# A hybrid conv and stick-breaking-attention layer on one core: banks, slab order and turning in the opening

**Profile.** One profiled execution on the slowest core, in us unless ns is written; L12 is line 12 of the kernel. 1 busy time (PEld: TensorE's weight loads), 2 busy tenths in 40 slices (PEclk: granted clock), 3 DMA queues, 4 the chain that ended last, 5 costly groups with the idle time before them and its releaser, 6 DMA issues. The chain is left out here.

```text
span 2834.8 us, 37422 instructions
## 1 busy us (share of the span) xinstructions
PE 2706.6 (95%) x13872; PEld 2273.7 (80%) x13872; DVE 1672.9 (59%) x2653; ACT 1069.4 (38%) x2144; POOL 453.2 (16%) x460
## 2 busy tenths in 40 slices
PE   7878789999999899999999999999999999999999
PEld 6756677788888788778888797778888887898998
DVE  6986776657773468357775357736888842212222
ACT  4333523456552212345554212244666630221221
POOL 2211210012220011022322002102333310000000
PEclk9999899999999999999999999999999999999999
DMA  9695597777777658465554846854455456353542
GB/s 315 236 342 180 166 357 261 288 254 272 273 264 299 243 197 278 174 246 182 179 185 163 315 166 207 268 208 154 139 189 188 144 178 256 138 204 134 195 162 93
DMA packets 262047, 616.19 MB, mean 217 GB/s; under 512 B 23217, under 2 KB 159409, under 8 KB 213741
## 3 DMA queue, kind: packets, MB, share of 16 engines
q1 hardware_dynamic: 261869, 613.80, 60.8%
HBM read 444.79 MB, written 168.94 MB: 217 GB/s over the span
## 5 line engine op out<-in xcount | busy, mean ns | idle before, releaser
L1973 PE MATMUL ps<-h2T_hi,w_s 128*128 128x512 f32 (+1 forms) x1280 | 465.1, 363 | 7.8 <-DMA w_s<-w_scratch 3.7
L1142 POOL TENSOR_TENSOR beta<-beta,stay 128x512 f32<-128x512 f32 (+3 forms) x328 | 312.9, 954 | 906.6 <-DVE stay L1819 870.6
L1975 PE MATMUL ps<-h2T_hi,w_s 128*128 128x512 f32 (+1 forms) x1280 | 453.8, 355 | 0.0
L1974 PE MATMUL ps<-h2T_lo,w_s 128*128 128x512 f32 (+1 forms) x1280 | 453.7, 354 | 0.0
L1889 DVE TENSOR_TENSOR resid<-ps,resid 128x512 f32<-128x512 f32 x256 | 174.7, 688 | 261.2 <-PE ps L2231 260.6
L1414 ACT ACTIVATE stay<-ps 128x512 f32<-128x512 f32 (+3 forms) x328 | 174.8, 533 | 370.5 <-PE ps L2169 215.2
L2229 PE MATMUL ps<-w_s,hid_hi 128*128 128x512 f32 x768 | 308.5, 402 | 0.0
L2230 PE MATMUL ps<-w_s,hid_lo 128*128 128x512 f32 x768 | 299.9, 390 | 0.0
L2231 PE MATMUL ps<-w_s,hid_hi 128*128 128x512 f32 x768 | 299.8, 390 | 0.0
L1489 ACT ACTIVATE ps<-ps 128x512 f32<-128x512 f32 (+1 forms) x160 | 81.3, 508 | 558.0 <-PE ps L1975 558.0
L1973 PEld LDWEIGHTS ps<-h2T_hi,w_s 128*128 128x128 f32 x1280 | 242.8, 190 | 39.6 <-DMA w_s<-w_scratch 3.8
(11 more groups left out here) (211 smaller groups left out, 5208.6 us busy)
## 6 DMA issues: line engine op xcount, KB each, us to landing
w_s<-w_scratch SPq DMA_DIRECT2D x282, 1024.0 KB, 7.9
w_scratch<-w_s SPq DMA_DIRECT2D x94, 1024.0 KB, 8.9
w_raw<-in_w_ff SPq DMA_DIRECT2D x64, 512.0 KB, 5.5
a_k<-k_scratch SPq DMA_DIRECT2D x80, 256.0 KB, 3.9
a_v<-v_scratch SPq DMA_DIRECT2D x80, 256.0 KB, 4.1
a_q<-q_scratch SPq DMA_DIRECT2D x64, 256.0 KB, 4.6
w_raw<-in_w_in SPq DMA_DIRECT2D x20, 512.0 KB, 7.7
mix_scratch<-ohl SPq DMA_DIRECT2D x66, 128.0 KB, 2.9
```

Source lines behind the costliest of these rows:

```text
L1142: nc.gpsimd.tensor_tensor(v[0:q.r, 0:n], v[0:q.r, 0:n], stay_of(q.z)[0:q.r, 1:n + 1], ALU.mult).then_inc(s_a, 1)
L1973: nc.tensor.matmul(out, w[0], x[0], start=start, stop=False)
L1974: nc.tensor.matmul(out, w[0], x[1], start=False, stop=False)
L1975: return nc.tensor.matmul(out, w[1], x[0], start=False, stop=stop)
```

**Old kernel.**

| | before |
|---|---|
| median of 3 runs | 2836.68 us |
| lowest, highest | 2835.9, 2837.76 us |
| the profiled execution | 2836.54 us |
| its span in the profile | 2834.8 us |
| PE busy | 2706.6 us (95%) |
| DVE busy | 1672.9 us (59%) |
| ACT busy | 1069.4 us (38%) |
| POOL busy | 453.2 us (16%) |
| bytes moved | 616.19 MB, mean 217 GB/s |

**Task.**

```
h = RMSNorm(x) * g_mix                                  # x: 2048 prompt tokens + 64 sampled ones, 1024 wide
a, gate, q, k, v = split(h @ w_in)                      # 5 x 512 columns
u = a * sigmoid(gate)
c = causal_dwconv(u, width 31) + b_dw
c = silu(LayerNorm(c)) @ w_pw                           # pointwise projection
q, k = RMSNorm per head (8 heads x 64)
z = q k^T / 8;  A[t,s] = sigmoid(z) * prod_(s<j<t) (1 - sigmoid(z[t,j]))    # strictly causal
x = x + concat(c, A v) @ w_out
x = x + relu(RMSNorm(x) @ w_ff1)^2 @ w_ff2
# also returned: k, v and the last 30 rows of u
```

**Modification.**

- Chunk 1's events alternate between banks 2 and 0; both turned halves use bank 1, one after the other, the second half two slots after the first.
- The pointwise slabs come after two of chunk 1's slabs in the order instead of after six.
- Three results (9, 10, 11) instead of two are turned beside chunk 0's output projection.
- Chunk 0's norm turns use banks (6, 7), (0, 1), (2, 3), (6, 7) instead of (6, 7) only; VectorE scales three tiles first and splits the first slab after the second tile's low parts.

```diff
--- before.py
+++ after.py
@@ -195,9 +195,9 @@
         elif c:
             w += proj + feed_forward_order(c - 1)
         else:
-            before = pw_slot(0) // 4 + 1
+
             front = [(sec, 1, j) for sec, _, j in proj]
-            w += proj + front[:before] + [("pw", 0, j) for j in range(2)] + front[before:]
+            w += proj + front[:2] + [("pw", 0, j) for j in range(2)] + front[2:]
         w += [("out", c, a) for a in range(8)]
     return w + feed_forward_order(NC - 1)
 
@@ -564,11 +564,11 @@
 
         def norm_bank(which, c, i, hf):
 
-            return 4 + hf if which else (2 * i + hf) % 3 if c == 1 else 6 + hf
+            return 4 + hf if which else (2 * i + hf) % 3 if c == 1 else (6, 0, 2, 6)[i] + hf if c == 0 else 6 + hf
 
         def norm_back(which, c):
 
-            return 3 if c == 1 and not which else 2
+            return 2 if which or c > 1 else 3 if c else 6
 
         def kv_place(c, head):
 
@@ -598,7 +598,7 @@
             return [4, 0, 1, 2, 3] if n > 4 else list(range(n))
         KVQ_BANK, KVQ_BANKS, TURNED = 4, 3, (3, 7)
 
-        OUT_TURN, OUT_TURNED = (10, 11), (6, 7)
+        OUT_TURN, OUT_TURNED = (9, 10, 11), (6, 7)
 
         TAIL_TURN = [(2, 6), (1, 3), (1, 3), (1, 3)]
 
@@ -669,31 +669,18 @@
 
 
 
-        def front_results():
-            out, evs = [("ag", ev) for ev in range(8)], kvq_events(1)
-            for s in range(len(evs) + 3):
-                if s >= 3 and evs[s - 3][0] != "v" and s - 3 not in OUT_TURN:
-                    out += [("turn", s - 3, q) for q in range(2)]
-                if s < len(evs):
-                    out.append(("event", s))
-            return out
-
-        front_in_order = front_results()
-
-        def front_bank(*what):
-            return front_in_order.index(what) % 3
-
-        def front_free(*what):
-
-            n = front_in_order.index(what) - 3
-            if n < 0:
+        def front_bank(kind, x, q=0):
+            return x % 3 if kind == "ag" else (2, 0)[x % 2] if kind == "event" else 1
+
+        def front_free(kind, x, q=0):
+
+            if kind == "turn":
+                return kqT_ok, 2 * (8 + kvq_events(1)[x][2]) + q
+            if kind == "event":
+                return taken(1, x - 2) if x >= 2 else (ag_u, 8) if x else (ag_sig, 7)
+            if x < 3:
                 return ag_u, 4
-            kind, x = front_in_order[n][:2]
-            if kind == "ag":
-                return (ag_sig if x % 2 else ag_u), 4 + x // 2 + 1
-            if kind == "event":
-                return taken(1, x)
-            return kqT_ok, 2 * (8 + kvq_events(1)[x][2]) + front_in_order[n][2] + 1
+            return (ag_u if x % 2 else ag_sig), 4 + (x - 3) // 2 + 1
 
         def ln_step(c, slot):
 
@@ -961,7 +948,7 @@
                     for s in range(len(kvq_events(1))):
                         if t == event_out(s) + 5:
                             store_kv(1, s)
-                        if t == event_out(s) + 10 and s not in OUT_TURN:
+                        if t == event_out(s) + 12 and s not in OUT_TURN:
                             store_turned(1, s)
                     if t == ln0(0):
                         att_begin(0)
@@ -1034,7 +1021,7 @@
                     load_resid(c, 4)
                 for s in range(2 * nt):
                     weights(TICK["out", c, s])
-                    if c == 0 and s in (2, 3):
+                    if c == 0 and 2 <= s < 2 + len(OUT_TURN):
                         store_turned(1, OUT_TURN[s - 2])
                     if 0 < c < NC - 1 and s == 2 and len(tiles(c + 1)) > 4:
                         load_x(c + 1, 4)
@@ -1289,15 +1276,15 @@
                     nc.scalar.copy(packed[0:r, m % 2, :, 0:HD],
                                    kn[0:r, m % 2, :].rearrange("p (h d) -> p h d", h=NH)).then_inc(pk_hi, 1)
 
-            def kvq_turned(c, s, banks):
+            def kvq_turned(c, s, banks, halves_of=(0, 1)):
 
                 sec, i, m = kvq_events(c)[s]
                 r = tiles(c)[i][1]
                 if sec == "v":
                     return
-                if m >= 2:
+                if m >= 2 and 0 in halves_of:
                     act.wait_ge(kq_st[m % 2], kq_stores(c, m - 2))
-                for q in range(2):
+                for q in halves_of:
                     act.wait_ge(kqT_ps, 2 * (8 * c + m) + q + 1)
                     nc.scalar.copy(kqT_at(c, m)[:, 4 * q:4 * q + 4, 0:r],
                                    ps[:, banks[q], 0:4 * r].rearrange("p (a b) -> p a b", a=4)).then_inc(kqT_ok, 1)
@@ -1345,8 +1332,9 @@
                             kvq_out(1, s, front_bank("event", s))
                         if t == event_out(s) + (1 if sec == "v" else 5):
                             kvq_high(1, s)
-                        if t == event_out(s) + 9 and sec != "v" and s not in OUT_TURN:
-                            kvq_turned(1, s, [front_bank("turn", s, q) for q in range(2)])
+                        for q in range(2):
+                            if t == event_out(s) + 9 + 2 * q and sec != "v" and s not in OUT_TURN:
+                                kvq_turned(1, s, [front_bank("turn", s)] * 2, (q,))
                     for step in steps[:1]:
                         att_later(0, step)
                     for step in steps[1:]:
@@ -1938,11 +1926,14 @@
                     norm_lo(1, c, nt - 1)
 
             nc.vector.memset(uT[:, :, 0:HIST], 0.0).then_inc(hist_ok, 1)
-            norm_scale(0, 0, 0)
+            for i in range(3):
+                norm_scale(0, 0, i)
             for i in range(4):
-                if i < 3:
-                    norm_scale(0, 0, i + 1)
                 norm_lo(0, 0, i)
+                if i == 0:
+                    norm_scale(0, 0, 3)
+                if i == 1:
+                    splits_until(-2.0)
             splits_until(0.0)
             dve.wait_ge(cache_hi, 1)
             nc.vector.tensor_tensor(packed[:, 0, :, HD:P], kn[:, 0, :].rearrange("p (h d) -> p h d", h=NH),
@@ -2092,8 +2083,8 @@
                     if t == att_first(0):
                         pe.wait_ge(pw_lo, CB)
                     for s, (sec, i, m) in enumerate(evs):
-                        if t == KVQ_AT + 4 * (s + 3) and sec != "v" and s not in OUT_TURN:
-                            for q in range(2):
+                        for q in range(2):
+                            if t == event_out(s) + 8 + 2 * q and sec != "v" and s not in OUT_TURN:
                                 pe.wait_ge(*front_free("turn", s, q))
                                 turn_packed(1, s, q, front_bank("turn", s, q))
                     for step in att_steps(0, t):
@@ -2314,7 +2305,7 @@
                 if c:
                     pe.wait_ge(f2_add, 8 * FFE * c)
                 else:
-                    pe.wait_ge(kqT_ok, 28)
+                    pe.wait_ge(kqT_ok, 2 * (16 - len(OUT_TURN)))
                     for done in all_taken(1):
                         pe.wait_ge(*done)
                 for hf in range(2):
@@ -2334,7 +2325,7 @@
                         ins.then_inc(out_ps, 1)
                         if hf == 0 and i < following:
                             norm_turn(0, c + 1, i)
-                        if c == 0 and ev < 2:
+                        if c == 0 and ev < len(OUT_TURN):
                             turn_both(1, OUT_TURN[ev], OUT_TURNED)
                         if hf and i:
                             norm_turn(1, c, i - 1)
```

**Predicted.** The prediction placed the effect in the opening, to about 410 us, where TensorE is not full; behind it TensorE runs near full rate. Minus 2.8, minus 8, plus 7, about minus 4: 2832.5 us from 2836.68, range 2820 to 2843.

**Outcome.** The kernel now needs 0.71% more time.

The changed kernel takes 2855.93 us (median of 4 runs, 2853.42 to 2860.78) against 2836.29 us before, measured beside it: a ratio of 1.0071, 95% interval 1.0059 to 1.0083 (the predicted 2832.5 us lay on the other side). It is 19.6 us slower. The profiled execution took 2853.42 us, the fastest of the four, with a span of 2851.6 us; it is 16.9 us above the profiled execution before.

What follows compares the result with a forecast made beforehand.

Steps and rivals of the forecast that it cites:

- three terms: In the kernel's opening: earlier start minus 2.8 us, chunk 1's result waits minus 8, slab order plus 7.
- The burst ahead of the queries: At 240.43 us, eight 1 MB loads instead of four issue before chunk 0's queries: some 7 us more waiting.
- The earlier start: First projection matmul begins near 20.5 instead of 23.27 us, by six banks and an earlier split: minus 2.8 us.
- Chunk 1's results: With two banks, waits for raw_kq go, the 4.39 us for packed stays: 8 of 10.5 us counted.
- far end: About 2843 us: longer burst starves first k results and queries for 14 us, only half the bank waits recovered.

Runs made afterwards that it cites:

- slabs back: The changed kernel with the pointwise slabs back at place 6 of chunk 1's order: 2829.5 us, ratio to the kernel before 0.9975.
- slabs at place 4: The changed kernel with the pointwise slabs at place 4 of chunk 1's order instead of place 2: 2839.13 us, ratio to the kernel before 1.0010.

**Why the prediction was wrong.**

The main cause of the 19.6 us is the new slab order, by which the two 1 MB weight slabs of the pointwise projection are loaded four places earlier. With it undone alone the kernel took 2829.5 us, 26.4 us less than the changed kernel and 6.5 us less than before (ratio 0.9975, interval 0.9964 to 0.9986); made alone in the kernel before it gave 2860.67 us. In the traces it costs in two stretches of about the same size. Against the kernel with the order undone, TensorE took 10.7 us more from chunk 0's first q turn to the first pointwise matmul (77.98 against 67.27 us), and 10.2 us more from there to the first scores that wait for queries (49.36 against 39.13 us). The rest of the 26.4 us between the medians is not placed by these two executions. The prediction, 2832.5 us with a range up to 2843, priced only the second stretch, and that too low. (Its three terms add up to minus 3.8 us, which gives 2832.9.)

- The missed step: the prediction followed the moved slabs only to the end of the pointwise projection, where the ring of eight places holds chunk 1's k slabs back. It did not ask what the earlier load does at its own place, and so put that at nothing. A slab at its first use is also split by ScalarE (high part) and VectorE (low part), and the split stands in their fixed order at a distance from the load. Moved forward, it landed between chunk 0's q results while the slab was still in flight behind 1 MB stores and loads: the raw slabs were issued from 146.19 us, ScalarE stood 12.75 us until 161.96, VectorE 8.70 us behind it, and TensorE 10.46 us for the low half of a q result (`packed`) that VectorE could not make meanwhile. With the split placed 8 ticks of the kernel's own order later, the store with it, and the loads as they were, this wait was gone and the kernel took 2841.81 us: 14.1 us less by medians, of which the trace places 9.6 us in this stretch.
- The burst ahead of the queries was forecast, mechanism and place: eight 1 MB loads instead of four before chunk 0's next queries. The term of "some 7 us" was somewhat small. The query wait grew from 4.51 to 13.00 us, by 8.5 us, and its stretch from 40.6 to 49.4 us. With four of the eight loads issued behind the queries the kernel took 2843.65 us, 12.3 us less by medians, with 11.2 us of it in that stretch. The size can be read off the landing time of the first queries: 11.0 us from issue behind four loads, 16.2 behind six, 20.6 and 20.9 behind eight, so some 2.4 us for each megabyte in front. In the kernel before, the first four already made it 12.1 us; 7 us for four more allows 1.75 us each, and the prediction did not say from what.
- The Trainium skill, page "DMA: Bandwidth & Descriptors", section "Queues, rings and completion order", says that each engine takes descriptors in the order of its ring. By that a small load pays for all that was issued before it on the same queue, and the landing times agree.
- The earlier start, "minus 2.8 us", came as said at its own place (first projection matmul 23.27 to 20.66); 1.2 us were left at chunk 0's first q turn. In this execution TensorE's granted clock from 20 to 50 us was 0.89 of full speed, where before it was 1.00. In the traces of two kernels with the same opening (the split placed later, and the four loads behind the queries) it was 1.00 there too, and TensorE reached the first q turn 4.5 and 3.0 us ahead of before. So what was lost of it in this execution goes with the clock (1.0 us of it before 52 us), and is not a price of the program. In the kernel with the order undone it was 1.5 us at that turn and 1.4 us at the first LayerNorm matmul, but TensorE was 1.3 us behind at the first pointwise matmul and 0.2 us ahead at the queries. Between the LayerNorm and the pointwise projection eight matmuls on `csq` took 5.40 us instead of 3.70, and ScalarE waited 3.35 us instead of 1.66 for VectorE's variances (`lnv`); why is open.
- Chunk 1's results: the three waits for `raw_kq`, the result after its gain (4.82, 3.91, 1.75 us), did go, and the 4.39 us for packed did stay. But the turned halves (`kqT_second`) in one bank brought 10.7 us of new waits. The stretch from the queries to the output projection still fell from 143.9 to 137.3 us, 6.6 us of the 8 forecast. TensorE's idle share of that is small, 30.0 to 27.8 us; its busy time fell from 113.9 to 109.5 us, as one result's turn moved out of the stretch and the granted clock was 0.92 of full speed instead of 0.89. The clock is not what the gain hangs on: with the slab order undone it was 0.89, as before, and the stretch took 137.7 us, 111.6 of them busy.
- The output projection, for which the prediction had no term, gave 2.5 us back: from its start to the third turn of the norm behind it 51.5 us instead of 49.0. The third turn's eight transposes are in it (eight such took 1.03 us at full clock), and the clock was granted at 0.66 in the first 5 us of it, where before it was full. No run separated the two.

The range failed because its far end was made of a larger burst and smaller gains, all from the costs already listed, and left no room for one that was not.

**What to carry to other kernels.**

When a load is moved in a ring, follow the slab through all that its place sets: when it is loaded, at which instruction its consumers stand for it in their own order, when its place comes free, and what is then issued at once. Ahead of a small urgent load, count the megabytes issued before it on the same queue; a burst that nobody needs yet can go behind it: here no wait for a v slab came of it. A change in several parts wants each part priced at its own place in the program, and the traces lined up by the same instruction show in one table where each part pays or costs.

**What the runs showed of the hardware.**

In this queue a 256 KB load's time to land follows what was issued ahead of it nearly in a straight line: 11.0, 16.2 and 20.9 us behind 4, 6 and 8 MB, against a median of 4.6 us over the whole kernel before. The longest time in each line is that of the first queries (slabs back, slabs at place 4, the kernel after):

```profile
DMA to landing us min/median/max: 3.7/8.9/11.0
DMA to landing us min/median/max: 13.1/15.1/16.2
DMA to landing us min/median/max: 3.8/17.8/20.9
```

Four more megabytes in 9.9 us are some 424 GB/s, an estimate from these times. Four microseconds in the middle of the stall after show it: the engines moved 422 GB/s, TensorE did nothing, and its granted clock had begun to fall (stretch, us, then busy us of PE, PEld, DVE, ACT, POOL, clock, DMA share, GB/s).

```profile
268.00:272.00 4.00, 0.00 (x0) 0.00 (x0) 0.00 (x0) 0.00 (x0) 0.00 (x0) 0.60 1.00 422
```

Chunk 1's results in two banks of their own and both turned halves in one made 10.7 us of new waits against 10.5 us of old ones, and the stretch was 6.6 us shorter all the same. No run changed the one without the other.
